# A hybrid GLA / mixture-of-experts step on one core: the router reads unnormalised tokens, with the second norm's scale in its weights

## The chip, the cores and the metric

One core of a Trainium2 chip runs the whole kernel as one program. The metric is the device time of one execution in microseconds (us). Times of before are the median of three runs; the profile is one further execution of the same program.

## The reference

One layer of a backbone, applied to 512 latent tokens and 128 context tokens of width D = 1024, all in fp32. What matters here comes after the mixer:

```
x      = x + gate1 * (concat(y_A, y_B) @ w_out)
h      = RMSNorm(x) * g_norm2 * (1 + scale2) + shift2
probs  = softmax(h @ w_router)            # 16 experts
gates, idx = top_k(probs per expert, C)   # 64 latent tokens, 16 context tokens per expert
y      = swiglu(h[idx] @ w_gate, h[idx] @ w_up) @ w_down * gates
x      = x + gate2 * scatter_add(y);  final RMSNorm
```

`scale2` and `shift2` are vectors over D, one pair for the latent tokens and one for the context tokens; RMSNorm(x) is x times one number per token.

## The kernel before

The tokens are five tiles of 128 rows: tiles 0 to 3 are latent, tile 4 is context. Every engine runs its own instruction queue in the order of the code and meets the others at semaphores. The kernel has three parts: the mixer (up to about 283 us), the stage that the change touches (283 to 374 us), and sixteen experts (374 us to the end).

The order on TensorE is written out by hand. `JOBS` is the list of TensorE jobs in the order in which they end; each ends with `end(ins, name)` and raises `job_done`. Four PSUM pairs of 128x1024 fp32 hold the results. `place_jobs` gives each job, in the order in which they claim a pair (`LATE` lists the order for this stage), the pair whose last job ends earliest, and `claim` makes TensorE wait until the readers of that pair's last job (`read_by`) are through. `result(eng, name)` makes another engine wait for a job's end.

The touched stage, for each tile t:

- `output_projection(t, half)` (L1897) multiplies the tile with one half of w_out, in three passes over high and low parts, 24 matmuls of 512 columns. Its inputs are split by ScalarE (`mixed_hi`, L904; `split_hi`, L726) and VectorE (`mixed_lo`, L1360; `split_lo`, L1126). Half 1 needs the splits of `wo1`, whose load is the last of the mixer's.
- VectorE multiplies by gate1 (L1426) and adds to x (L1429, `x2_ready`). ScalarE takes the sum of squares and its root (`second_norm`, L698 and L925). VectorE makes the reciprocal with one Newton step (`inverse_of`, L1068 to L1073) and the normalised rows `xr` (`normalise`, L1085).
- TensorE turns `xr` into columns (`turn_rows`, L1665, job `x2T`). ScalarE (`h2_turn`, L938) and VectorE (`high_chunks`, L1407) each copy four of the eight 128x128 blocks into `h2T` while they apply scale2 and shift2. TensorE multiplies by the router weights (`router`, L1910, job `lg`), 8 products in two passes each, 16 columns wide. VectorE copies the logits out (`router_row`, L1414).
- ScalarE's queue stores the rows `xr` to DRAM (`hn`, from which the experts gather) and x to the sum that the experts add to.

After tile 3's logits come the softmax of the latent tokens (L1447 to L1454, exponential on ScalarE, L962), the turn of the probabilities (`pT`, L1937 and L1939), its copy (L1459), eight rounds of top-8 on 48 rows of 256 (L1468 to L1473), the merge of the two halves (`merge_halves`, L1478 to L1484, `selr_ready`), and the turn of the indices (`ixT`, L1945). The index copy (L1496) lets GpSimd gather the first expert's 64 rows (L606); TensorE turns them (L1986) and expert 0 begins.

The context tile goes beside this: ScalarE copies its projection out of PSUM in halves (`ctx_half`, L959), GpSimd multiplies and adds (L589, L591, `x2c_ready`), ScalarE takes the square sum, GpSimd the root (L594 to L599, `rootc_ready`), ScalarE the normalised rows (L970, `xrc_ready`); then `x2T4`, eight copies on ScalarE, `lg4`, its own softmax and top-k. `keep_warm(name, n)` (L1962) puts 2n passes of filler matmuls in front of a job.

On SP's queue the experts' weights are loaded, 2 MB each, into nine slots (`load_rows`, L492). Loads 0 to 5 belong to expert 0, 6 to 11 to expert 1. Load 6 goes into the place of ring slot 4, where gate1's rows and one `h2T` buffer lie until then; it waits for `x2c_ready`. Load 7 waits until the context's sums are stored, load 8 for the last indices.

Of the kernel before, what the change touches and what calls it, by code (L numbers as in the profile page):

```python
# [26 lines left out]
P = 128  # L27
# [13 lines left out]
E = 16  # L41
# [59 lines left out]
def first_phase_jobs():  # L101

    jobs = ["prm"] + [f"xT{t}" for t in range(NT)] + ["mod0", "mod2", "modT0", "modT2"]
    jobs += ["mod1", "mod3", "modT1", "modT3", "q0", "q1", "k0", "alow", "k1", "la0", "la1"]
    jobs += ["v0", "v1", "mod4", "v2", "mod9", "v3", "v4", "ks0", "ks1", "modT4", "modT9", "la2"]
    jobs += ["xc0", "mod5", "xc1", "mod10", "xc2", "modT5", "xc3", "modT10", "ks2"]
    jobs += ["xv0", "la3", "mod6", "xv1", "mod11", "xv2", "modT6", "xv3", "modT11", "ks3"]
    jobs += ["og0", "mod7", "kv0", "kv1", "og1", "kv2", "kv3", "og2", "modT7", "kv4", "og3"]
    jobs += ["xb0", "mod8", "att0", "att1", "xb1", "modT8", "o0", "att2", "o1", "oT0", "att3", "xb2"]
    jobs += ["oT1", "o2", "att4", "o3", "oT2", "o4", "oT3", "xb3", "oT4", "g1_0", "g1_1"]  # L110
    jobs += ["wo0", "wo1", "x2T0", "wo2", "lg0", "x2T1", "lg1", "wo3", "x2T2", "x2T3", "lg2", "lg3", "pT", "wo4", "x2T4", "ixT", "lg4", "pTc", "ixTc", "pcT", "g2_0", "g2_1"]
    return jobs
# [5 lines left out]
OPENED = ["q0", "q1", "k0"]  # L118
LATE = ["wo0", "wo1", "wo2", "x2T0", "lg0", "x2T1", "wo3", "lg1", "x2T2", "wo4", "x2T3", "lg2", "lg3", "pT"]
HELD = {"q0": "modT3", "q1": "modT3", "k0": "modT3", "wo4": "pT"}  # L120
# [65 lines left out]
def build(nc, x_prompt, x_sample, s_fwd, s_bwd, c, c_ctx, w_mod, b_mod, g_norm1, g_norm2, w_in, w_conv, b_conv,  # L186
# [3 lines left out]
    with ctx:  # L190
# [9 lines left out]
        def small(name, shape, dt=F32):  # L200
# [27 lines left out]
        last = small("last", [P, 6, 2])  # L228
        logits = small("logits", [P, NT, E])
        w_router_sb = small("w_router_sb", [P, KC, E])  # L230

# [76 lines left out]
        pad_rows = at("pad_rows", RTK + 7680, [E, P])  # L308

        hn = nc.dram_tensor("hn", [T, D], F32, kind="Internal").ap()  # L310
        sum_l = nc.dram_tensor("sum_l", [T_LAT, D], F32, kind="Internal").ap()
# [11 lines left out]
            u_ready conv_mid conv_ready ya_ready og_act og_ready kv_ready state_step att_ready o_sq o_norm  # L323
            yb_ready g1_ready g2_ready wo_half wo_read x2_ready h2_low h2_high lg_ready exp_ready
            smax_ready probs_ready probsT_ready selr_ready idx_ready wo4_read x2c_ready rootc_ready xrc_ready xs_ctx xTc_done xTp_first xT_first state_out fin_state dve_chain act_chain
# [8 lines left out]
         u_ready, conv_mid, conv_ready, ya_ready, og_act, og_ready, kv_ready, state_step, att_ready, o_sq,  # L334
         o_norm, yb_ready, g1_ready, g2_ready, wo_half, wo_read, x2_ready, h2_low, h2_high, lg_ready,
         exp_ready, smax_ready, probs_ready, probsT_ready, selr_ready, idx_ready, wo4_read, x2c_ready, rootc_ready, xrc_ready, xs_ctx, xTc_done, xTp_first, xT_first, state_out, fin_state, dve_chain,
# [16 lines left out]
        for t in range(NT):  # L353
# [7 lines left out]
            read_by[f"lg{t}"] = [(lg_ready, t + 1)]  # L361
        read_by["wo4"] = [(wo4_read, 2)]
        read_by["pTc"] = [(probsT_ready, 2)]
        read_by["ixT"] = [(idx_ready, 1)]
# [67 lines left out]
        def _(sp):  # L432
# [76 lines left out]
            load_rows(5)  # L509
            sp.wait_ge(x2c_ready, 2)  # L510
            load_rows(6)
# [152 lines left out]
        def _(act):  # L664
# [268 lines left out]
            def h2_turn(t, half=0):  # L933
                pp = result(act, f"x2T{t}")
                if t >= 2:
                    act.wait_ge(job_done, job(f"lg{t - 2}") + 1)
                for k in range(KC // 2 * half, KC // 2 * half + KC // 2):
                    ins = a.activation(h2T[t % 2][:, k, :], pp[:, k * P:(k + 1) * P], ACT.Identity,  # L938
                                       bias=mod[:, 3 * KC + k, vec(t):vec(t) + 1],
                                       scale=scale2[:, k, vec(t):vec(t) + 1])  # L940
                ins.then_inc((h2_low, h2_high)[half], 1)

            act.wait_ge(scale_ready, 3)
            for t in range(NT - 1):
                if 1 <= t < NT - 2:
                    h2_turn(t - 1)
                if t + 2 < NT:
                    mixed_hi(t + 2)
                second_norm(t)
                if t == NT - 2:  # L950
                    h2_turn(t - 1)
                store_rows(t)
            h2_turn(NT - 2)

# [12 lines left out]
            act.wait_ge(x2c_ready, 2)  # L967
            square_sum(NT - 1)
            act.wait_ge(rootc_ready, 1)
            a.activation(xr[:, 0, :], x_sb[:, NT - 1, :], ACT.Copy, scale=rms[:, 5, NT - 1:NT]).then_inc(xrc_ready, 1)  # L970
            h2_turn(NT - 1)
            h2_turn(NT - 1, 1)
            act.dma_start(hn[tile(NT - 1), :], xr[:, 0, :]).then_inc(hn_out[0], 16)
# [61 lines left out]
        def _(dve):  # L1035
# [364 lines left out]
            dve.wait_ge(g1_ready, 2)  # L1400

            def high_chunks(t):
                pp = result(dve, f"x2T{t}")
                if t >= 2:
                    dve.wait_ge(job_done, job(f"lg{t - 2}") + 1)
                for k in range(KC // 2, KC):
                    ins = v.tensor_scalar(h2T[t % 2][:, k, :], pp[:, k * P:(k + 1) * P],  # L1407
                                          scale2[:, k, vec(t):vec(t) + 1], mod[:, 3 * KC + k, vec(t):vec(t) + 1],
                                          ALU.mult, ALU.add)
                ins.then_inc(h2_high, 1)  # L1410

            def router_row(t):
                pp = result(dve, f"lg{t}")
                v.tensor_copy(logits[:, t, :], pp[:, 0:E]).then_inc(lg_ready, 1)  # L1414

            dve.wait_ge(scale_ready, 3)
            for t in range(NT - 1):
                if t >= 2:
                    dve.wait_ge(hn_out[t % 2], 16 * (t // 2))
                    dve.wait_ge(job_done, job(f"x2T{t - 2}") + 1)  # L1420
                pp = pairs[PAIR[f"wo{t}"]]
                dve.wait_ge(x_in[t], 32)
                for half in range(2):
# [17 lines left out]
            router_row(NT - 2)  # L1441

# [179 lines left out]
        def _(pe):  # L1622
# [30 lines left out]
            def mod_turn(u):  # L1653
# [275 lines left out]
            router(3)  # L1929
            output_projection(4, 0, range(5, KC))  # L1930

# [181 lines left out]
```

## Time and profile before

| | |
|---|---|
| median of three runs | 935.1 us (935.05 to 936.36) |
| the profiled execution | 934.86 us |
| its span | 933.1 us |
| TensorE busy | 876.1 us (94%) |
| VectorE, ScalarE, GpSimd busy | 286.6, 229.1, 86.2 us |
| HBM | 292 GB/s over the span |

The profile is of one execution. Its span is the time from the first to the last instruction; the execution's own time is 1.8 us longer. A busy share is an average over three parts with different limits, so a change in one part is judged by what that part waits for last: the chain of waits follows the last instruction back to whatever released it. The granted clock is that of TensorE: 1.00 is 2.4 GHz, 0.50 is 1.2 GHz.

### The profile page before, as it was taken

To read this page: it belongs to the slowest core of one execution; us is meant where nothing else is said; L and a number is where in the kernel's file an instruction comes from. 1 tells how busy PE (TensorE), PEld (TensorE's weight loads), DVE (VectorE), ACT (ScalarE), POOL (GpSimd) and SP (SyncE) were. 2 spreads that over 40 slices of the span, in tenths; PEclk is the share of its full clock that TensorE was granted. 3 is DMA by queue.
4 is the path that set the end of the run, shared out by engine and by line. 5 is a ranking of instruction groups with operands and counts; after the bars stand their busy time and mean duration, and the time that the engine had idled before them with its cause. 6 is when DMAs were issued, how large, how long until landed. Compare 5 with 4: busy or idle time off the path is not lost.

```text
span 933.1 us, 14292 instructions
## 1 busy us (share of the span) xinstructions
PE 876.1 (94%) x6267; PEld 494.4 (53%) x6267; DVE 286.6 (31%) x589; ACT 229.1 (25%) x449; POOL 86.2 (9%) x87
## 2 busy tenths in 40 slices
PE   5798999999999995999999999999999999999994
PEld 4587889889897885333333333333333333333331
DVE  3455443668545645211011011101101101101215
ACT  5457343453224322211011011101101101101132
POOL 1000000000000012110110110011011011011013
PEclk9899999999999998999999999999999999999997
DMA  8914454552329239699999999999999999999973
GB/s 325 308 38 164 143 176 152 190 182 91 103 113 359 105 130 370 212 354 392 380 389 402 380 380 409 380 378 403 385 379 395 394 379 389 400 381 392 410 280 126
DMA packets 86180, 273.33 MB, mean 293 GB/s; under 512 B 6068, under 2 KB 9112, under 8 KB 86120
## 3 DMA queue, kind: packets, MB, share of 16 engines
q1 hardware_dynamic: 78376, 255.15, 71.3%
q0 software_dynamic: 6128, 11.87, 5.6%
q10 hardware_dynamic: 1616, 5.42, 1.5%
q8 instruction: 49, 0.80, 0.4%
q14 instruction: 11, 0.09, 0.0%
HBM read 257.94 MB, written 14.55 MB: 292 GB/s over the span
## 4 chain that ended last, share of the span: by engine, by line
PE 80%; DMA 7%; DVE 5%; ACT 4%; issue 2%; SPq 1%; POOL 1%; POOLq 0%; ACTq 0%; DVEq 0%
PE pair L2023 24%; PE pair L2040 12%; PE pair L1686 12%; PE pair L2063 11%; PE pair L2072 6%; PE pair L1897 5%; DMA p1w<-in_w_mod 4%; DMA p1w<-in_w_in 2%; PE pair L1722 2%; PE pair L1650 2%; DVE aT L1546 1%; DVE act_c L1544 1%; DMA p1w<-in_w_out 1%; ACT act_c L1009 1%; PE pair L1910 1%
## 5 line engine op out<-in xcount | busy, mean ns | idle before, releaser
L2023 PE MATMUL pair<-ring,xT 128*64 128x512 f32 x1024 | 225.3, 596 | 0.2 <-ACT xT L983 0.2
L2023 PEld LDWEIGHTS pair<-ring,xT 128*64 128x64 f32 x1024 | 72.2, 137 | 142.4 <-issue 142.3
L2063 PE MATMUL pair<-ring,aT 128*64 128x512 f32 x512 | 113.4, 595 | 1.1
L2040 PE MATMUL pair<-ring,xT 128*32 128x512 f32 x1024 | 113.2, 594 | 0.9 <-DVE xT L1533 0.9
L1005 ACT ACTIVATE act_l<-pair 128x512 f32<-128x512 f32 x16 | 9.6, 597 | 347.9 <-PE pair L2023 347.9
L1686 PE MATMUL pair<-hT_hi,w_hi 128*128 128x320 f32 x320 | 75.7, 318 | 5.8 <-DVE w_lo L1126 5.8
L1542 DVE TENSOR_TENSOR act_l<-act_l,pair 128x512 f32<-128x512 f32 x16 | 11.0, 687 | 207.8 <-ACT act_l L1005 207.8
L2040 PEld LDWEIGHTS pair<-ring,xT 128*32 128x32 f32 x1024 | 32.0, 110 | 79.7 <-issue 79.7
L1686 PE MATMUL pair<-hT_hi,w_lo 128*128 128x320 f32 x320 | 73.5, 311 | 0.0
L1686 PE MATMUL pair<-hT_lo,w_hi 128*128 128x320 f32 x320 | 73.4, 311 | 0.0
L2063 PEld LDWEIGHTS pair<-ring,aT 128*64 128x64 f32 x512 | 35.3, 137 | 68.8 <-issue 64.0
L625 POOL DMA_INDIRECT sum_l<-y_l,row_l x15 | 23.5, 1569 | 403.8 <-DVE y_l L1537 403.8
L1686 PEld LDWEIGHTS pair<-hT_hi,w_hi 128*128 128x128 f32 x320 | 53.5, 190 | 12.5 <-issue 11.6
L2072 PE MATMUL pair<-ring,aTc 128*32 128x256 f32 x1024 | 58.9, 381 | 0.0
L1686 PEld LDWEIGHTS pair<-hT_lo,w_hi 128*128 128x128 f32 x320 | 54.0, 189 | 0.0
L1686 PEld LDWEIGHTS pair<-hT_hi,w_lo 128*128 128x128 f32 x320 | 54.0, 190 | 0.0
L2072 PEld LDWEIGHTS pair<-ring,aTc 128*32 128x32 f32 x1024 | 31.5, 110 | 32.1 <-issue 13.0
L1544 DVE TENSOR_TENSOR act_c<-act_c,pair 64x512 f32<-64x512 f32 x16 | 11.0, 690 | 102.2 <-ACT act_c L1009 102.2
L1126 DVE TENSOR_TENSOR w_lo<-p1w,w_hi 128x1024 fp32r<-128x1024 f32 x24 | 29.0, 1223 | 42.0 <-ACT w_hi L726 41.8
L991 ACT ACTIVATE xT<-pair,mod,scale 128x64 f32<-128x64 f32 x120 | 37.1, 415 | 7.9 <-PE pair L1982 7.9
L1537 DVE SCALAR_TENSOR_TENSOR y_l<-pair,gain,gate_l 128x512 f32<-128x512 f32 x16 | 12.0, 750 | 74.8 <-PE pair L2063 74.8
L1897 PE MATMUL pair<-wo_hi,yT_hi 128*128 128x512 f32 x80 | 32.3, 404 | 1.4 <-DVE yT_lo L1360 1.4
(283 smaller groups left out, 972.4 us busy)
## 6 DMA issues: line engine op xcount, KB each, us to landing
ring<-in_w_gate SPq DMA_DIRECT2D x32, 2048.0 KB, 25.3
ring<-in_w_up SPq DMA_DIRECT2D x32, 2048.0 KB, 17.6
ring<-in_w_down SPq DMA_DIRECT2D x32, 2048.0 KB, 20.5
p1w<-in_w_mod SPq DMA_DIRECT2D x12, 2048.0 KB, 8.6
p1w<-in_w_in SPq DMA_DIRECT2D x6, 2048.0 KB, 7.9
x_sb<-in_x_sample SPq DMA_DIRECT2D x8, 512.0 KB, 4.8
p1w<-in_w_out SPq DMA_DIRECT2D x2, 2048.0 KB, 8.7
hn<-xr ACTq DMA_DIRECT2D x5, 512.0 KB, 2.7
```

The lines of the kernel that those rows point to most:

```text
L625: g.indirect_dma_start(rows_l, bass.IndirectOffsetOnAxis(ap=row_l[:, e:e + 1], axis=0), y_l[:, e % 2, :], None, compute_op=ALU.add).then_i ...
L991: ins = a.activation(xT[:, k % 2, kk, 0:CAP_L], xT_ps(kk)[:, 0:CAP_L], ACT.Identity, bias=mod[:, 3 * KC + kk, 0:1], scale=scale2[:, kk, 0:1])
L1126: v.tensor_tensor(w_lo[place][:, :, tile(j)], p1w[place][:, :, tile(j)], rounded(name)[:, :, tile(j)].bitcast(F32), ALU.subtract).then_inc ...
L1544: v.tensor_tensor(act_c[0:64, :], act_c[64:P, :], ctx_ps[64:P, :], ALU.mult).then_inc(act_c_ready, 1)
L1650: ins = mm(pp[g:g + 32, 0:512], silu_c[:, k, :], w[:, k, :], start=k < 4, stop=k >= 4)
L1686: ins = mm(pp[:, s * 512:s * 512 + HALF], w, h[:, s * HALF:(s + 1) * HALF], start=k == 0 and i == 0, stop=k == KC - 1 and i == 2)
L1722: ins = mm(pp[:, cols], h, w, start=k == 0 and i == 0, stop=k == KC - 1 and i == 2)
L1897: ins = mm(pp[:, half * 512:(half + 1) * 512], y, w, start=k == 0 and i == 0, stop=k == KC - 1 and i == 2)
L2023: ins = mm(ps[64 * n:64 * n + 64, :], xt[:, kk, 0:CAP_L], w[:, j, n * 512:(n + 1) * 512], start=kk == 0, stop=kk == KC - 1)
L2040: ins = mm(ctx_ps[32 * g:32 * g + 32, :], xt[:, kk, CAP_L:96], w[:, j, n * 512:(n + 1) * 512], start=kk == 0, stop=kk == KC - 1)
L2063: ins = mm(y_ps[0][r:r + 64, :], aT[:, j, 64 * fh:64 * fh + 64], wd[:, j, n * 512:(n + 1) * 512], start=fh == 0 and j == 0, stop=fh == 1 a ...
L2072: ins = mm(y_ps[1][32 * b:32 * b + 32, 0:256], aTc[:, j, 32 * fh:32 * fh + 32], down[fh][:, j, 256 * b:256 * b + 256], start=fh == 0 and j ...
```

## The change

The tokens are turned before they are normalised. `w_scaled` = w_router times scale2, one set for latent and one for context; the product of shift2 and w_router is one vector of 16 numbers for each of the two kinds (`shift_products`, job `rb`), which is spread over all 128 rows by a product with a broadcast column of the identity (`shift_spread`, job `rbT`). The logits become (x @ w_scaled) times the token's inverse root plus that vector. The normalised rows are still made and stored for the experts' gather. With it the order of the stages changes on TensorE, ScalarE and VectorE, and load 6 waits for `lg4`, since `w_scaled` lies in the slot that it fills. Semaphore declarations and buffer declarations are left out below.

```diff
-    jobs += ["wo0", "wo1", "x2T0", "wo2", "lg0", "x2T1", "lg1", "wo3", "x2T2", "x2T3", "lg2", "lg3", "pT", "wo4", "x2T4", "ixT", "lg4", "pTc", "ixTc", "pcT", "g2_0", "g2_1"]
+    jobs += ["rb", "rbT", "wo0", "wo1", "x2T0", "x2T1", "lg0", "wo2", "lg1", "x2T2", "wo3", "lg2", "x2T3", "lg3", "pT", "wo4", "x2T4", "ixT", "lg4", "pTc", "ixTc", "pcT", "g2_0", "g2_1"]
-LATE = ["wo0", "wo1", "wo2", "x2T0", "lg0", "x2T1", "wo3", "lg1", "x2T2", "wo4", "x2T3", "lg2", "lg3", "pT"]
+LATE = ["wo0", "rbT", "wo1", "x2T0", "wo2", "x2T1", "lg0", "lg1", "wo3", "x2T2", "lg2", "wo4", "x2T3", "lg3", "pT"]
...
@@ SP
-            sp.wait_ge(x2c_ready, 2)
+            sp.wait_ge(job_done, job("lg4") + 1)
             load_rows(6)
@@ ScalarE, h2_turn
-                for k in range(KC // 2 * half, KC // 2 * half + KC // 2):
-                    ins = a.activation(h2T[t % 2][:, k, :], pp[:, k * P:(k + 1) * P], ACT.Identity,
-                                       bias=mod[:, 3 * KC + k, vec(t):vec(t) + 1],
-                                       scale=scale2[:, k, vec(t):vec(t) + 1])
-                ins.then_inc((h2_low, h2_high)[half], 1)
+                rows = slice(KC // 2 * half, KC // 2 * half + KC // 2)
+                a.activation(h2T[t % 2][:, rows, :], pp[:, 512 * half:512 * half + 512].rearrange("p (k n) -> p k n", n=P),
+                             ACT.Copy).then_inc((h2_low, h2_high)[half], 1)
+
             for t in range(NT - 1):
-                if 1 <= t < NT - 2:
-                    h2_turn(t - 1)
+                second_norm(t)
                 if t + 2 < NT:
                     mixed_hi(t + 2)
-                second_norm(t)
-                if t == NT - 2:
-                    h2_turn(t - 1)
                 store_rows(t)
-            h2_turn(NT - 2)
+                h2_turn(t)
@@ ScalarE, context
             square_sum(NT - 1)
+            h2_turn(NT - 1)
+            h2_turn(NT - 1, 1)
             act.wait_ge(rootc_ready, 1)
             a.activation(xr[:, 0, :], x_sb[:, NT - 1, :], ACT.Copy, scale=rms[:, 5, NT - 1:NT]).then_inc(xrc_ready, 1)
-            h2_turn(NT - 1)
-            h2_turn(NT - 1, 1)
+            act.wait_ge(xrc_ready, 1)
@@ VectorE
             dve.wait_ge(g1_ready, 2)
+            dve.wait_ge(job_done, job("oT4") + 1)
+            dve.wait_ge(scale_ready, 3)
+            dve.wait_ge(decay_in, 144)
+            for i in range(2):
+                ins = v.tensor_tensor(w_scaled[:, :, i, :], w_router_sb[:, :, :],
+                                      scale2[:, :, i:i + 1].to_broadcast([P, KC, E]), ALU.mult)
+            ins.then_inc(wscaled_ready, 1)
+            pp = result(dve, "rb")
+            v.tensor_copy(shifted[:, :], pp[0:2, 0:E]).then_inc(rb_ready, 1)
...
-                for k in range(KC // 2, KC):
-                    ins = v.tensor_scalar(h2T[t % 2][:, k, :], pp[:, k * P:(k + 1) * P],
-                                          scale2[:, k, vec(t):vec(t) + 1], mod[:, 3 * KC + k, vec(t):vec(t) + 1],
-                                          ALU.mult, ALU.add)
-                ins.then_inc(h2_high, 1)
+                v.tensor_copy(h2T[t % 2][:, KC // 2:, :], pp[:, 512:1024].rearrange("p (k n) -> p k n", n=P)
+                              ).then_inc(h2_high, 1)
...
-                v.tensor_copy(logits[:, t, :], pp[:, 0:E]).then_inc(lg_ready, 1)
+                v.scalar_tensor_tensor(out=logits[:, t, :], in0=pp[:, 0:E], scalar=rms[:, 5, t:t + 1],
+                                       in1=shift_rows[:, vec(t), :], op0=ALU.mult, op1=ALU.add).then_inc(lg_ready, 1)
@@ VectorE, loop over tiles
-                if 1 <= t < NT - 1:
-                    high_chunks(t - 1)
+                if t == 0:
+                    pp = result(dve, "rbT")
+                    v.tensor_copy(shift_rows[:, :, :], pp[:, 0:2 * E].rearrange("p (v e) -> p v e", v=2)
+                                  ).then_inc(rbT_ready, 1)
                 if t + 2 < NT:
                     mixed_lo(t + 2)
+                if t == NT - 2:
+                    high_chunks(t)
                 dve.wait_ge(root_ready, t + 2)
                 inverse_of(rms, slice(t, t + 1), EPS)
                 normalise(t)
-                if t >= 2:
-                    router_row(t - 2)
-            high_chunks(NT - 2)
-            router_row(NT - 3)
+                if t < NT - 2:
+                    high_chunks(t)
+                if t:
+                    router_row(t - 1)
             router_row(NT - 2)
...
+            dve.wait_ge(rootc_ready, 1)
             router_row(NT - 1)
@@ TensorE
+            def turn_tile(t):
+                pe.wait_ge(*((x2_ready, 2 * t + 2) if t < NT - 1 else (x2c_ready, 2)))
+                turn_rows(f"x2T{t}", NT, x_sb[:, t])
+
+            def shift_products():
+                pe.wait_ge(mod_ready, 10)
+                pe.wait_ge(decay_in, 144)
+                pp = claim(pe, "rb")
+                for k in range(KC):
+                    ins = mm(pp[0:2, 0:E], mod[:, 3 * KC + k, :], w_router_sb[:, k, :], start=k == 0, stop=k == KC - 1)
+                end(ins, "rb")
+
+            def shift_spread():
+                pe.wait_ge(rb_ready, 1)
+                pp = claim(pe, "rbT")
+                for i in range(2):
+                    ins = mm(pp[:, i * E:(i + 1) * E], ident[0:2, i:i + 1].to_broadcast([2, P]), shifted[:, :],
+                             start=True, stop=True)
+                end(ins, "rbT")
...
-                    ins = mm(pp[:, 0:E], h2T[t % 2][:, k, :], w_router_sb[:, k, :], start=k == 0, stop=k == KC - 1)
+                    ins = mm(pp[:, 0:E], h2T[t % 2][:, k, :], w_scaled[:, k, vec(t), :], start=k == 0, stop=k == KC - 1)
...
+            shift_products()
             output_projection(0, 0)
+            shift_spread()
             output_projection(1, 0)
             output_projection(0, 1)
             output_projection(1, 1)
+            turn_tile(0)
             output_projection(2, 0)
-            turn_rows("x2T0", NT + 1, xr[:, 0])
+            turn_tile(1)
+            pe.wait_ge(wscaled_ready, 1)
+            router(0)
             output_projection(2, 1)
-            router(0)
-            turn_rows("x2T1", NT + 2, xr[:, 1])
+            router(1)
             output_projection(3, 0)
-            router(1)
+            turn_tile(2)
             output_projection(3, 1)
-            turn_rows("x2T2", NT + 3, xr[:, 0])
-            output_projection(4, 0, range(5))
-            turn_rows("x2T3", NT + 4, xr[:, 1])
             router(2)
+            output_projection(4, 0, range(1))
+            turn_tile(3)
+            output_projection(4, 0, range(1, 2))
             router(3)
-            output_projection(4, 0, range(5, KC))
+            output_projection(4, 0, range(2, KC))
...
             keep_warm("x2T4", 6)
-            pe.wait_ge(xrc_ready, 1)
-            turn_rows("x2T4", NT + 4, xr[:, 0])
+            turn_tile(4)
```

## Rows read from the trace of the kernel before

**Rows 1.** The page, the chain that ended last, by engine.

```profile
PE 80%; DMA 7%; DVE 5%; ACT 4%; issue 2%; SPq 1%; POOL 1%; POOLq 0%; ACTq 0%; DVEq 0%
```

**Rows 2.** The chain of the whole span: start us, us, what.

```profile
413.43 13.88 PE pair L2023 x64
...
447.15 13.88 PE pair L2023 x64
```

**Rows 3.** The same chain from the output projection to expert 0.

```profile
283.10 27.50 PE pair L1897 x120
...
316.96 1.69 PE pair L1910 x16
318.65 0.92 PE pair L1665 x8
...
338.02 3.55 PE pair L1910 x32
341.58 3.55 PE pair L1897 x9
...
355.08 1.16 ACT xr L698 x2
...
359.57 1.97 PE pair L1665 x8
361.54 2.30 PE pair L1962 x16
...
368.49 1.79 PE pair L1962 x16
...
372.62 0.60 PE pair L1986 x4
```

**Rows 4.** Timeline of VectorE: start us, us, engine, line, operation [idle before <-releaser].

```profile
282.96 0.69 DVE L1354 TENSOR_TENSOR yT<-pair,og_sb 128x512 f32<-128x512 f32 x1
...
288.60 4.63 DVE L1126 TENSOR_TENSOR w_lo<-p1w,wo_hi 128x1024 fp32r<-128x1024 f32 x4 [3.82 <-ACT wo_hi L726]
...
343.16 0.23 DVE L1454 TENSOR_TENSOR probs<-probs,smax 128x64 f32<-128x64 f32 x1
...
346.11 0.41 DVE L1459 COPY probs_half<-pair 48x256 f32<-48x256 f32 x1 [2.73 <-PE pair L1939]
...
358.54 0.21 DVE L1484 TENSOR_TENSOR selr<-merge 16x64 f32<-16x64 f32 x1
```

**Rows 5.** Timeline of TensorE: the first projection, tile 3's turn, the end of the last projection.

```profile
283.10 0.50 PE L1897 MATMUL pair<-wo_hi,yT_hi 128*128 128x512 f32 x1 [1.42 <-DVE yT_lo L1360]
...
336.93 1.09 PE L1665 MATMUL pair<-ident,xr 128*128 128x128 f32 x8 [0.30 <-DVE xr L1085]
...
351.57 1.50 PE L1962 MATMUL pair<-ident 128*128 128x128 f32 x12
```

**Rows 6.** Busy time by stretch: its length, each engine, then granted clock, DMA share, GB/s.

```profile
279.20:281.70 2.50, 2.48 (x23) 2.23 (x21) 1.83 (x2) 2.10 (x3) 0.00 (x0) 1.00 0.67 153
...
31.40:34.80 3.40, 3.40 (x13) 3.40 (x14) 3.39 (x4) 3.40 (x6) 0.00 (x0) 0.50 1.04 386
...
90.75:96.20 5.45, 5.45 (x25) 5.45 (x26) 3.46 (x3) 3.09 (x3) 0.00 (x0) 0.50 0.69 263
...
342.00:345.30 3.30, 3.30 (x10) 2.16 (x8) 0.96 (x5) 0.33 (x2) 0.00 (x0) 0.50 0.00 0
...
372.75:376.10 3.35, 3.19 (x14) 1.56 (x15) 0.00 (x0) 2.47 (x8) 0.00 (x0) 0.50 0.28 66
```

**Rows 7.** Timelines of GpSimd and of the DMA issues on ScalarE and SP.

```profile
364.50 1.23 POOL L606 DMA_INDIRECT xs<-hn,gather_idx  x1 [6.17 <-DVE gather_idx L1496]
...
362.11 0.46 ACTq L974 DMA_DIRECT2D sum_c<-x_sb  x1
...
355.08 0.37 SPq L492 DMA_DIRECT2D ring<-in_w_gate  x1
...
374.11 0.37 SPq L492 DMA_DIRECT2D ring<-in_w_up  x1
```

More of the change, by code:

```diff
@@ L229, in build @@
         logits = small("logits", [P, NT, E])
+        shifted = small("shifted", [2, E])
+        shift_rows = small("shift_rows", [P, 2, E])
         w_router_sb = small("w_router_sb", [P, KC, E])
@@ L308, in build @@
         pad_rows = at("pad_rows", RTK + 7680, [E, P])
+        w_scaled = at("w_scaled", R_KST + 8192, [P, KC, 2, E])
         hn = nc.dram_tensor("hn", [T, D], F32, kind="Internal").ap()
@@ L323, in build @@
             u_ready conv_mid conv_ready ya_ready og_act og_ready kv_ready state_step att_ready o_sq o_norm
-            yb_ready g1_ready g2_ready wo_half wo_read x2_ready h2_low h2_high lg_ready exp_ready
+            yb_ready g1_ready g2_ready wscaled_ready rb_ready rbT_ready wo_half wo_read x2_ready h2_low h2_high lg_ready exp_ready
             smax_ready probs_ready probsT_ready selr_ready idx_ready wo4_read x2c_ready rootc_ready xrc_ready xs_ctx xTc_done xTp_first xT_first state_out fin_state dve_chain act_chain
@@ L334, in build @@
          u_ready, conv_mid, conv_ready, ya_ready, og_act, og_ready, kv_ready, state_step, att_ready, o_sq,
-         o_norm, yb_ready, g1_ready, g2_ready, wo_half, wo_read, x2_ready, h2_low, h2_high, lg_ready,
+         o_norm, yb_ready, g1_ready, g2_ready, wscaled_ready, rb_ready, rbT_ready, wo_half, wo_read, x2_ready, h2_low, h2_high, lg_ready,
          exp_ready, smax_ready, probs_ready, probsT_ready, selr_ready, idx_ready, wo4_read, x2c_ready, rootc_ready, xrc_ready, xs_ctx, xTc_done, xTp_first, xT_first, state_out, fin_state, dve_chain,
@@ L362, in build @@
         read_by["wo4"] = [(wo4_read, 2)]
+        read_by["rb"] = [(rb_ready, 1)]
+        read_by["rbT"] = [(rbT_ready, 1)]
         read_by["pTc"] = [(probsT_ready, 2)]
@@ L936, in h2_turn @@
                     act.wait_ge(job_done, job(f"lg{t - 2}") + 1)
-                for k in range(KC // 2 * half, KC // 2 * half + KC // 2):
-                    ins = a.activation(h2T[t % 2][:, k, :], pp[:, k * P:(k + 1) * P], ACT.Identity,
-                                       bias=mod[:, 3 * KC + k, vec(t):vec(t) + 1],
-                                       scale=scale2[:, k, vec(t):vec(t) + 1])
-                ins.then_inc((h2_low, h2_high)[half], 1)
-            act.wait_ge(scale_ready, 3)
+                rows = slice(KC // 2 * half, KC // 2 * half + KC // 2)
+                a.activation(h2T[t % 2][:, rows, :], pp[:, 512 * half:512 * half + 512].rearrange("p (k n) -> p k n", n=P),
+                             ACT.Copy).then_inc((h2_low, h2_high)[half], 1)
             for t in range(NT - 1):
-                if 1 <= t < NT - 2:
-                    h2_turn(t - 1)
+                second_norm(t)
                 if t + 2 < NT:
                     mixed_hi(t + 2)
-                second_norm(t)
-                if t == NT - 2:
-                    h2_turn(t - 1)
                 store_rows(t)
-            h2_turn(NT - 2)
+                h2_turn(t)
             def ctx_half(half):
@@ L1405, in high_chunks @@
                     dve.wait_ge(job_done, job(f"lg{t - 2}") + 1)
-                for k in range(KC // 2, KC):
-                    ins = v.tensor_scalar(h2T[t % 2][:, k, :], pp[:, k * P:(k + 1) * P],
-                                          scale2[:, k, vec(t):vec(t) + 1], mod[:, 3 * KC + k, vec(t):vec(t) + 1],
-                                          ALU.mult, ALU.add)
-                ins.then_inc(h2_high, 1)
+                v.tensor_copy(h2T[t % 2][:, KC // 2:, :], pp[:, 512:1024].rearrange("p (k n) -> p k n", n=P)
+                              ).then_inc(h2_high, 1)
             def router_row(t):
                 pp = result(dve, f"lg{t}")
-                v.tensor_copy(logits[:, t, :], pp[:, 0:E]).then_inc(lg_ready, 1)
-            dve.wait_ge(scale_ready, 3)
+                v.scalar_tensor_tensor(out=logits[:, t, :], in0=pp[:, 0:E], scalar=rms[:, 5, t:t + 1],
+                                       in1=shift_rows[:, vec(t), :], op0=ALU.mult, op1=ALU.add).then_inc(lg_ready, 1)
             for t in range(NT - 1):
+                pp = pairs[PAIR[f"wo{t}"]]
+                dve.wait_ge(x_in[t], 32)
                 if t >= 2:
                     dve.wait_ge(hn_out[t % 2], 16 * (t // 2))
-                    dve.wait_ge(job_done, job(f"x2T{t - 2}") + 1)
-                pp = pairs[PAIR[f"wo{t}"]]
-                dve.wait_ge(x_in[t], 32)
                 for half in range(2):
```

## The prediction

> **What bounds the kernel now.** I first read the page's chain of waits: 80% of the span is TensorE work, 7% DMA, and only a few per cent are VectorE, ScalarE and waits [rows 1]. Then the same chain in order of time. From 413.43 us on it repeats the same pattern: one expert starts at 413.43, the next at 447.15, so 33.72 us each, with no DMA in the chain [rows 2]. The change touches nothing in that part. So the time moves by as much as the turn of expert 0's first rows moves, 372.62 us in this trace.
>
> Third, the chain of the stage in between, from the first output projection to expert 0 [rows 3]. TensorE is the bound from 283.10 to about 346 us: it waits only once, 0.30 us for the normalised tile 3, until 336.93 [rows 5]. From there two chains run beside each other and both end in the turn of the indices, `ixT`, which starts right behind the 2.30 us of filler that begins at 361.54, about 363.8. Chain (a) is VectorE's top-k: the transposed probabilities are copied at 346.11 and the merged indices are written at 358.54 to 358.76 [rows 4]. Chain (b) is the context tile: projection done 351.57 [rows 5], residual done 355.08, square sum, GpSimd's root, normalised rows, turn at 359.57 (1.97), filler 361.54 (2.30). Chain (b) ends 5 us after (a), so `ixT` waits for (b). Behind `ixT` come the index copy, the gather issued on GpSimd at 364.50 [rows 7], and its landing, which lets TensorE turn the first rows at 372.62 [rows 3]. The profiled execution took 934.86 us for a span of 933.1; I sum against it, and the median of the runs is 935.1, 0.24 more.
>
> **What the change removes.** The context turn no longer waits for the root and the normalised rows. Chain (b) becomes, counted from the copy at 346.11: projection end 351.57, so +5.46; residual done 3.5 us later (355.08), +8.97; the turn, 0.92 at full clock at 318.65 [rows 3] or 1.97 as now; filler, 1.79 as at 368.49 [rows 3] or 2.30. That is 11.7 to 13.3 us behind the copy. Chain (a) stays at 358.76 - 346.11 = 12.65, about 12.8 with the hand-over. Now `ixT` starts 17.7 us behind the copy. I take 12.85 after: **-4.85 us** (bounds -4.4 and -4.9, since below 12.8 chain (a) holds it). Top-k is late next.
>
> In the loop over tiles, the turns take rows before their normalisation. That removes the wait before 336.93 and its hand-over: **-0.35 us** (bounds -0.3 and -0.4).
>
> The eight scaled copies per tile become two plain ones of 128x512. They were already beside TensorE's matmuls; for all tiles but the last they still are. For tile 3 a copy must end while three matmuls (0.68 us) run, and an operation of VectorE on 128x512 is as long, 0.69 at 282.96 [rows 4]. Cost 0 to 0.1, taken as 0.
>
> **What it adds, and where.** (1) `rb`, sixteen passes with 2 columns of weights, stands in front of the first projection. TensorE is idle there for 1.42 us [rows 5]. Sixteen router passes, with 128 columns of weights, take 1.69 (316.96) [rows 3], an upper bound; together with the next item it is hidden. Cost 0.
>
> (2) Worked out from the order in which PSUM pairs are claimed: `rb` takes the pair of `xb3`, so `wo0` falls to the pair of `oT4` and must wait until VectorE has read that, 282.96 + 0.69 = 283.65 [rows 4], not 283.10. **+0.55 us** (bounds 0.5 and 0.7).
>
> (3) The large one. `shift_spread` stands on TensorE right behind the first half projection, and its first instruction waits for `rb_ready`. VectorE gives that only behind the four splits of `wo1`, which its queue has ahead: they run 288.60 to 293.23, themselves waiting for the last w_out load [rows 4]. Then come two multiplications of 128x128 with a broadcast operand. The nearest row is 128x64 in 0.23 (343.16) [rows 4]; I take 0.25 each. The copy of 2x16 is at most as long as that row, I take 0.2. So `rb_ready` comes at 293.23 + 0.5 + 0.2 + 0.05 = 294.0. The first half projection, started at 283.65, takes 27.50/5 = 5.50 [rows 3] and ends at 289.15. TensorE stands still for **+4.85 us** (bounds 4.6 and 5.3), although the next half projection needs nothing of this. Everything on TensorE's queue is behind that wait. Nothing later gives it back, as TensorE is the bound up to 346 us.
>
> (4) `rbT` itself: four passes into 128 columns, 0.11 each by the router rows, and up to twice that at the low clock: **+0.45 us** (0.4 to 0.9).
>
> (5) The clock. After the 2.3 us wait that ends at 372.62 the granted clock is 0.50 (1.2 GHz) until 376.1; elsewhere it was low with a busy TensorE for 3.4 us (31.4 to 34.8) and for 5.45 us (90.75 to 96.2) [rows 6]. Work in such a stretch runs at half speed, so it costs half its length. A standstill of 4.85 us is longer than the one at 372.62. I take 3.4 us, **+1.7 us** (bounds +0.9 and +2.7).
>
> (6) At 342.00 to 345.30 the clock is also 0.50 with TensorE fully busy [rows 6]. No standstill precedes it, but two routers in one piece, 3.55 us of 16-column passes (338.02) [rows 3]. The nine matmuls behind them took 3.55 us (341.58), where nine of the others take 2.06. The other routers come singly, 1.69 us (316.96), and the clock stays at 1.00 there. The change puts three matmuls, the turn of tile 3 and three more between the two routers, so I take this stretch away: half of 3.4, **-1.7 us** (bounds -1.7 and 0).
>
> The Trainium skill ("TensorE: Matmul & The Clock Gate", Part 4: PE-mode transpose) speaks against (6): it says that a transpose does not count as busy TensorE work in the way a matmul does, so the turn between the routers would not help. By it the low stretch would stay and the sum be 1.7 us larger. The row of 279.20 to 281.70, turns alone and the clock at 1.00, followed by a wait of 1.4 us without a fall [rows 6], rather speaks against it.
>
> (7) Edits with one answer, no cost. Scaling the router weights is in (3). VectorE's read of the logits adds a product to a 16-column copy. It reads a root that is finished earlier in its own queue, and for the context one that GpSimd finishes about 2 us after the square sum, ahead of `lg4`. The exponential's table load (now idle time before 342) moves behind the two stores of tile 3 on ScalarE and may delay the probabilities by 1 us; but the turn `pT` stands behind 18 matmuls, 4.1 us, which hide it.
>
> (8) DMA. Load 6 goes from 355.08 to after `lg4`, about 367; it is first used by expert 1 at 413.43, so some 20 us are left even at 25 us to landing. Load 7 waits for the context sums. Those are issued at 362.11 now [rows 7] and about 3 us later after, because the root comes behind the turn on ScalarE; load 7 goes from 374.11 to about 377, and load 8 waits for the indices anyway. Cost 0. On SP nothing queued behind load 6 is needed sooner.
>
> **Sum.** To the copy of `pT`: 0.55 + 4.85 + 0.45 + 1.7 - 0.35 - 1.7 = +5.5. From there to `ixT`: -4.85. Net +0.65. The gather's 8.1 us to TensorE (364.50 to 372.62) and expert 0 stay. 934.86 + 0.65 = 935.5, against the median of the runs 935.7 us. 0.2% is 1.9 us, about what a measurement of this kernel can tell from no change. So: a gain of 4.85 paid back by the standstill; the forecast is no measurable change.
>
> **Rivals.** A (slower): the clock is low for longer. Place: the last 18 matmuls of the context's first half, 4.1 us, directly behind the last router. Price: the 1.7 us of (6) do not go away, and up to 1.0 more if (5) is like the 5.45 us stretch: 937.4 to 938.4. It decides as soon as 1.3 us of it come true. For it: six us there hold only six full matmuls. Against: single routers never pulled the clock down.
>
> B (faster): the clock is kinder. The standstill costs no low stretch (-1.7) and expert 0 starts at full clock, since with an earlier `lg4` the fillers lie otherwise. The low stretch there has 2.3 us of expert 0 in it, worth 1.15: 932.9. For it: the fall came only at the very end of the 2.3 us wait. Against: 4.85 us is twice that.
>
> C (the standstill does not happen, because VectorE's read of `rb` is not behind the splits as I read the code): -4.85 and -1.7 more: 929.2. Both queues run in order, so little speaks for it.
>
> D (the first gather lands later): it is now issued together with the context's three stores (1.1 MB), which before were issued 2.4 us ahead, and load 6 joins them. Their bytes at about 400 GB/s are 2.8 us, an upper bound: 936.7 to 938.2. Against: it already needed 8.1 us beside loads and stores.
>
> **How the numbers follow.** Forecast (935.7, its own range 934.3 to 936.9) 50%; A 26%; B 12%; C 4%; D 8%, of which half within 0.2%.  Slower: 26 + 4 + 2 from the forecast's upper tail = 32%. Faster: 12 + 4 + 1 = 17%. Same: 51%. The range goes down to B's 932.9 and up to A's 938.5; beyond lie C and the ends of A and D together.
>
> **What would show it.** A wait of TensorE of 4 to 5 us at 289 for a VectorE copy (step 3), and none before the turn of tile 3; a granted clock of 0.50 behind it (5) and 1.00 at the context's matmuls (6); `ixT` 12.8 us behind the copy of `pT` and started by the merge (removal); the gather 8.1 us before the first rows. The prediction is wrong if the standstill is absent, if `ixT` still follows the context chain, or if experts take other than 33.72 us.

## The result

The changed kernel takes 941.95 us (median of three, 940.16 to 942.01) against 935.1. The ratio is 1.0062, 95% interval 1.0044 to 1.0079. In a second comparison it was 1.0075 (1.0049 to 1.0101). It is slower by 0.6 to 0.8%, and the forecast was 935.7, no change, with a range up to 938.5. The prediction was wrong.

The profiled execution took 940.16 us, 5.3 more than that of before. The page shows a chain of the same kind, so the cause is not a new bound but waits and speed inside one stage:

```profile
PE 81%; DMA 7%; DVE 6%; ACT 3%; issue 1%; SPq 1%; POOLq 0%; ACTq 0%; DVEq 0%
```

The chain of that execution in order of time (start us, us, what) answers to [rows 3]. A note for reading: this execution reached the stage 0.92 us earlier than the one of before (the turns of gate 1, right ahead of it, start at 278.85 and not 279.77). So 0.92 is added to each difference below.

```profile
290.96 1.22 DVE w_lo L1126
292.18 0.40 DVE w_scaled L1406 x2
292.71 1.03 PE pair L1688 x4
293.75 19.17 PE pair L1928 x72
...
341.07 1.69 PE pair L1941 x16
342.76 0.80 PE pair L1928 x3
343.56 0.89 PE pair L1696 x8
344.47 0.69 DVE h2T L1416
...
345.85 0.77 DVE xr L1085
346.63 0.33 ACTq L936
346.99 0.45 ACTq L937
347.55 0.60 ACT h2T L944
348.19 1.96 PE pair L1941 x16
350.15 5.81 PE pair L1928 x18
```

The reader sees two places where the chain leaves TensorE. The first is at 290 to 292.7: VectorE's last split, the two products of `w_scaled`, then `rbT` (L1688). The second is at 344.5 to 348.2. It goes from VectorE's copy (L1416) to its normalised rows (L1085), to two DMA issues on ScalarE's queue (L936, L937), to ScalarE's copy (L944), and only then to the router. TensorE's own timeline gives the two waits in brackets:

```profile
282.87 0.47 PE L1928 MATMUL pair<-wo_hi,yT_hi 128*128 128x512 f32 x1 [1.63 <-DVE yT L1354]
...
292.71 1.03 PE L1688 MATMUL pair<-shifted,ident 2*128 2x16 f32 x4 [4.14 <-DVE shifted L1410]
...
348.19 1.96 PE L1941 MATMUL pair<-w_scaled,h2T 128*128 128x16 f32 x16 [3.06 <-ACT h2T L944]
...
365.81 1.09 PE L1696 MATMUL pair<-ident,x_sb 128*128 128x128 f32 x8 [2.03 <-POOL x_sb L597]
...
369.51 0.23 PE L1980 MATMUL pair<-ident,selr 16*128 16x16 f32 x1 [0.82 <-DVE selr L1494]
...
379.09 0.68 PE L2020 MATMUL pair<-ident,xs 64*128 64x64 f32 x8 [0.41 <-issue]
```

And the busy time by stretch (length, PE, PEld, DVE, ACT, POOL, granted clock, DMA share, GB/s), which answers to [rows 6]:

```profile
292.70:299.10 6.40, 6.38 (x17) 5.19 (x18) 1.25 (x2) 0.00 (x0) 0.00 (x0) 0.50 1.03 412
...
345.20:348.10 2.90, 0.00 (x0) 0.00 (x0) 1.40 (x6) 0.56 (x1) 0.00 (x0) 1.00 0.23 90
350.50:353.80 3.30, 3.30 (x9) 2.55 (x9) 1.07 (x5) 0.26 (x1) 0.00 (x0) 0.50 0.00 0
```

The clock was at 0.50 (1.2 GHz) for 6.4 us behind the first wait, and for 3.3 us behind the second. That gives the account of the profiled execution:

| step | forecast us | measured us | from |
|---|---|---|---|
| `wo0` waits for another pair's reader | +0.55 | +0.69 | 282.87 and 0.92, against 283.10 |
| TensorE waits for `rb` | +4.85 | +4.14 | 4.14 in brackets |
| `rbT` | +0.45 | +1.03 | L1688 |
| low clock behind it | +1.7 | +2.7 | 72 matmuls in 19.17, at 5.50 per 24 they need 16.5 |
| wait before tile 3's turn | -0.35 | -0.35 | no bracket on the turn at 343.39 |
| router 3 waits for ScalarE's copy | 0 | +3.06 | 3.06 in brackets |
| low clock near the last routers | -1.7 | 0 | 3.3 us at 0.50, as before |
| sum to the copy of `pT` | +5.5 | +11.6 (the rows above: 11.3) | 356.76 + 0.92 - 346.11 |
| from there to `ixT` | -4.85 | -4.9 | 12.75 against 17.66 |
| gather to first turned rows | 0 | +0.7 | 8.84 against 8.12 |
| expert 0 and the rest | 0 | -1.2 | below |
| in all | +0.65 | +6.2, less 0.92 is 5.3 | spans |

The last-but-one row is rival B's second piece. Before, the clock was 0.50 over the first 2.3 us of expert 0 [rows 6]; here it was back at 1.00 by then:

```profile
380.00:384.00 4.00, 3.90 (x20) 1.53 (x22) 0.02 (x1) 2.03 (x7) 0.00 (x0) 1.00 1.04 415
```

This row differs from one execution to the next and cannot be put down to the change. In a second profile of the same changed kernel (943.88 us) expert 0 began at the low clock again: its first sixteen matmuls took 5.33 us, where they took 3.65 here and 4.80 in the profile of before.

```profile
382.37 5.33 PE L2057 MATMUL pair<-ring,xT 128*64 128x512 f32 x16 [0.34 <-ACT xT L983]
```

### The profile page after: what moved, and what is told of

Its sections match the earlier page's. It is cut to its first block, busy times and chain, and to the rows that moved or that the text cites. A ratio compares the mean times of both kernels' runs of the same rounds, so it can differ in the third digit from the quotient of the medians.

```text
span 938.4 us, 14310 instructions
## 1 busy us (share of the span) xinstructions
PE 881.4 (94%) x6287; PEld 499.5 (53%) x6287; DVE 284.8 (30%) x581; ACT 223.7 (24%) x431; POOL 86.2 (9%) x87
## 4 chain that ended last, share of the span: by engine, by line
PE 81%; DMA 7%; DVE 6%; ACT 3%; issue 1%; SPq 1%; POOLq 0%; ACTq 0%; DVEq 0%
PE pair L2057 24%; PE pair L1717 12%; PE pair L2074 12%; PE pair L2097 11%; PE pair L2106 6%; PE pair L1928 5%; DMA p1w<-in_w_mod 4%; DMA p1w<-in_w_in 2%; PE pair L1753 2%; PE pair L1661 2%; DVE aT L1557 1%; DVE act_c L1555 1%; PE pair L1941 1%; ACT act_c L1009 1%; DMA p1w<-in_w_out 1%
```

## The experiments

Theory T: the loss is made of the wait for `rb` with the low clock behind it, and of router 3's wait for a copy that stands behind the stores on ScalarE's queue; the context turn is a real gain under them. Rivals: the added work itself, the crowding of the routers, and the DMA loads that start later. Executions of one kernel differ by 7 to 8 us within a comparison (before: 932.7 to 941.5 over three of them, medians 936.6 to 937.3), so only ratios with their intervals are compared, and a profile is read for its waits, not for its total. "Points" are hundredths of that ratio to before; one is 9.4 us.

**The changed kernel again**

> The changed kernel again, beside the others on one chip. Measured before: 940.16 to 942.01 us against 935.1 (profiled execution 940.16, +5.3). Theory T (a standstill of TensorE for rb with a low clock behind it, plus a wait of the router of tile 3 for ScalarE): +5 to +7 us again. Theory D (the difference comes from DMA, load 6 or a later gather): the same total, but the gather would take clearly more than 8.1 us.

Measured: 942.83 us against 936.62, ratio 1.0075 (1.0049 to 1.0101). Behind the wait for `rb` (here 4.45 us) and behind router 3's wait (3.06 again) the clock is low at the same places in its profile; expert 0 is at the low clock too, which it was not in the first one. The gather landed after 8.5 us (before 8.0), so D has 0.5 us here, and 0.7 in the first profile.

**One half projection ahead of `shift_spread`**

```diff
             output_projection(0, 0)
-            shift_spread()
             output_projection(1, 0)
+            shift_spread()
```

`LATE` has `wo1` ahead of `rbT` with it.

> shift_spread stands one half projection later on TensorE, behind output_projection(1, 0) and not before it. T: VectorE is through with rb at 292.5 in the trace of the changed kernel and the half projection ends at about 293.9, so no wait is left. It takes away the wait (4.14 us), half of the low-clock stretch behind it (2.7) and half of rbT's 1.03 (it ran at the low clock): -7.3 us against the changed kernel, 934 to 935 us. The wait of router 3 (3.06 us, for ScalarE's copy) stays. Theory W (the cost is the added work, not where the wait stands): under 1 us of difference.

Measured: 936.45 us against 936.62, ratio 0.9999 (0.9983 to 1.0016). That is 0.76 points below the changed kernel of the same comparison, 7 us where 7.3 were expected. W falls: the same work is there. The profiled execution was the slowest of its ten and shows that the new place is only just late enough. There VectorE's copy of `rb` came 1.83 us too late, as TensorE's timeline shows:

```profile
297.58 0.77 PE L1688 MATMUL pair<-shifted,ident 2*128 2x16 f32 x4 [1.83 <-DVE shifted L1410]
...
346.14 3.60 PE L1941 MATMUL pair<-w_scaled,h2T 128*128 128x16 f32 x16 [3.06 <-ACT h2T L944]
```

It came late because the last load of w_out did: VectorE stood idle for 6.81 us before the splits, where it was 3.7 to 4.0 in the other profiles of the changed kernel. In the profile with both edits the same place has no wait. The second row is the other fault, untouched: the same 3.06 us, and the router itself took 3.60 instead of 1.9, because here the clock fell directly behind the wait.

**VectorE's block ahead of the splits, TensorE untouched**

```diff
+            dve.wait_ge(job_done, job("oT4") + 1)
+            dve.wait_ge(scale_ready, 3)
...
+            v.tensor_copy(shifted[:, :], pp[0:2, 0:E]).then_inc(rb_ready, 1)
             for j in range(4):
                 split_lo("wo1", j)
...
-            dve.wait_ge(job_done, job("oT4") + 1)
-            dve.wait_ge(scale_ready, 3)
...
-            v.tensor_copy(shifted[:, :], pp[0:2, 0:E]).then_inc(rb_ready, 1)
```

> The changed kernel with TensorE's order untouched, but VectorE's block (scaled weights, copy of rb) stands ahead of the four splits of wo1 in its queue, where VectorE is idle for 3.7 us. T: rb_ready comes at about 284.6, so TensorE does not wait; the wait of router 3 stays. Against the changed kernel -7 us, like the first edit: ratio to before about 0.999 to 1.001. Theory P (the place on TensorE matters by itself, rbT splits the projections or the pairs fall worse): less than half of that.

Measured: 935.79 us against 936.66, ratio 0.9996 (0.9978 to 1.0014), as expected. On VectorE (start us, us, operation) the block ends at 286.8, with 3.3 us still idle behind it:

```profile
286.21 0.49 DVE L1400 TENSOR_TENSOR w_scaled<-w_router_sb,scale 128x128 f32<-128x128 f32 x2
286.62 0.15 DVE L1404 COPY shifted<-pair 2x16 f32<-2x16 f32 x1
290.07 4.63 DVE L1126 TENSOR_TENSOR w_lo<-p1w,wo_hi 128x1024 fp32r<-128x1024 f32 x4 [3.30 <-ACT wo_hi L732]
```

TensorE passes `rbT` at 290.93 without a wait, and it takes 0.61 us there and not 1.03. P falls. So the cost came from the place in VectorE's queue, and either end of the pair mends it.

**The same wait alone, in the kernel before**

```diff
             output_projection(0, 0)
+            pe.wait_ge(wlo_ready, len(SPLITS))
             output_projection(1, 0)
```

> The kernel before with one line more: behind the first half projection TensorE waits for the last split of wo1 (VectorE, 293.23 us in the trace of before), as it does in the changed kernel through rb. Nothing else of the change. T: a standstill of 4.6 us, then a low clock for one or two stretches (3.4 to 5.4 us busy, half of it lost, 1.7 to 2.7), none of it given back: +6.3 to +7.3 us against before. Theory G (later waits of the stage absorb it, so that other parts of the change made the time): clearly less than 4 us.

Measured: 942.33 us against 936.66, ratio 1.0071 (1.0048 to 1.0095), so 4.5 to 8.9 us. The wait in its profile is 4.28 us. The clock is 0.50 from 290.3 to 293.8, so for 2.9 us of work behind the wait, which costs 1.4: 5.7 us together, below the 6.3 to 7.3 expected but inside the measured interval. G falls: one line of waiting, without any other part of the change, makes the kernel as slow as the whole change does. Nothing in the stage gives the wait back. First the row of TensorE's timeline with the wait in brackets, then the stretch behind it in the view by stretch:

```profile
290.92 0.80 PE L1897 MATMUL pair<-wo_hi,yT_hi 128*128 128x512 f32 x1 [4.28 <-DVE w_lo L1126]
```

```profile
290.30:293.80 3.50, 2.88 (x7) 2.33 (x8) 1.86 (x3) 0.00 (x0) 0.00 (x0) 0.51 1.02 410
```

**The turn's copy ahead of the stores on ScalarE**

```diff
-                store_rows(t)
                 h2_turn(t)
+                store_rows(t)
```

> On ScalarE h2_turn(t) stands ahead of store_rows(t) in the loop over tiles. T: router 3 waited until 348.19 for a copy of 0.60 us that ScalarE began only after VectorE's root and normalised rows (346.6) and two DMA issues. The copy can begin at 344.5, so the wait of 3.06 us goes: -3.0 us. If the low-clock stretch at 350.4 to 353.8 came from this wait, it goes too (-1.7), together -4.7: 936 to 939 us. Theory C (routers 2 and 3 so close together lower the clock anyway): only -3.0, with the granted clock at 0.50 behind router 3 still.

Measured: 936.71 us against 936.62, ratio 1.0008 (0.9987 to 1.0029), 0.67 points or 6 us below the changed kernel, where 3.0 or 4.7 were expected; with the two intervals the difference is 3 to 9 us, so 4.7 fits and 3.0 hardly. The 3.06 us wait is down to 0.13, and in the view by stretch the clock stays at 1.00 through both routers and the 18 matmuls behind them:

```profile
341.80:348.00 6.20, 6.07 (x48) 5.43 (x47) 3.55 (x10) 2.04 (x4) 0.00 (x0) 1.00 0.00 0
348.00:352.20 4.20, 4.20 (x20) 3.23 (x19) 1.28 (x6) 1.54 (x2) 0.00 (x0) 1.00 0.63 250
```

C falls: the crowding of the routers, with one turn and six matmuls between them, does not lower the clock. The low stretch came with the wait. It is there in all four profiles that have the wait (3.4 us long in two, 6.8 in the other two), and in none of the five that lack it. Where it is 6.8 us long it costs about 3.3 us and not 1.7, which may be why the edit brought more than expected. This profile also has a low stretch that no edit explains: 286.2 to 289.6, inside the first half projection, behind an idle time of 1.63 us that all profiles of the changed kernel have. It made that projection longer, so the wait for `rb` is only 2.46 us there.

**Both edits**

> Both edits. T: they add up, -7.3 -3.0 and perhaps -1.7 against the changed kernel: 929 to 931.5 us, so faster than the kernel before by 4 to 6 us, since the context turn ahead of its root is worth 4.9 us that nothing pays back any more. Theory W: no faster than before.

Measured: 930.15 us against 936.62, ratio 0.9936 (0.9903 to 0.9969), as T expected: 1.4 points below the changed kernel, and 0.3 to 1.0% faster than the kernel before. Its chain has TensorE alone from the first output projection to the turn of the probabilities; this is the part with the last two routers:

```profile
335.42 1.69 PE pair L1941 x16
337.11 0.80 PE pair L1928 x3
337.91 0.87 PE pair L1696 x8
338.78 0.70 PE pair L1928 x3
339.48 0.13 issue
339.61 1.93 PE pair L1941 x16
341.54 4.19 PE pair L1928 x18
```

**Both edits, the context turn behind its normalised rows again**

```diff
+                if t == NT - 1:
+                    pe.wait_ge(xrc_ready, 1)
                 turn_rows(f"x2T{t}", NT, x_sb[:, t])
```

and on ScalarE the two `h2_turn(NT - 1)` stand behind the normalised rows.

> The kernel with both edits (930.15 us against 936.62 in the last comparison), but the context tile's turn waits for its normalised rows again and ScalarE copies it behind them, as before the change. T: this alone is the change's gain, 4.4 to 4.9 us, so ratio to before about 0.998 to 1.000. Theory N (the gain is fewer and plainer copies on ScalarE and VectorE, or the wait before tile 3's turn): within 1 us of the kernel with both edits, 0.993 to 0.995.

Measured: 933.26 us against 936.66, ratio 0.9970 (0.9951 to 0.9988). Neither expectation holds alone. Against both edits it lost 0.34 points, 3.2 us, with intervals that overlap, so the size is uncertain. The profile suggests why it is under 4.9. `ixT` came 18.84 us behind the copy of `pT`, against 12.76 with both edits: the whole gain was undone there, and 1.7 us more, as the fillers before `ixT` ran at the low clock (3.61 us for 1.95). But the first gather landed sooner, from its issue:

```profile
DMA to landing us min/median/max: 4.3/4.3/4.3
```

With both edits it is:

```profile
DMA to landing us min/median/max: 8.3/8.3/8.3
```

From `ixT` to the first turned rows it was 5.8 us and not 9.1. So of the 6.1 us that `ixT` lost, 3.3 came back, and 2.8 are left. An `ixT` that comes later meets less DMA work under way (load 5 had landed by then); some of what its early start wins is lost again in the landing.

**Load 6 later in the kernel before**

```diff
-            sp.wait_ge(x2c_ready, 2)
+            sp.wait_ge(job_done, job("lg4") + 1)
             load_rows(6)
```

> The kernel before with load 6 held back until lg4, as in the changed one. T: no effect, within 0.1% of before, since the weights are first used some 40 us later. Theory D (DMA work that starts later is missing later): +1 to +3 us.

Measured: 934.33 us against 936.66, ratio 0.9975 (0.9957 to 0.9993). Both expectations missed: it is faster by 0.7 to 4.0 us. The first gather landed after 5.5 us and not 8.0, and from `ixT` to the first turned rows it was 6.5 us and not 8.9. So this part of the change, which I had at nothing, was a gain by itself in the kernel before. That it comes through the landing is likely but not shown: in its profile expert 0 also began at the full clock (1.2 us), and the last run below speaks against it. In the changed kernel, where `ixT` is earlier against the loads and load 5 is still under way, the gather landed no sooner (8.8 and 8.5 us).

**Holding more loads**

With both edits, load 6 also waits for the first gather's landing:

> The kernel with both edits, and load 6 waits for the first gather's landing as well. Holding load 6 until lg4 made the kernel before 2.3 us faster, where the gather then took 4.4 us instead of 8.1. Theory Q (the gather is late because weight loads are under way; the later any of them starts, the sooner it lands): here loads 4 and 5 are still ahead of it, so a gain of 0 to 2 us against both edits. Theory S (it is load 6 alone that counts): 3 to 4 us.

Measured: 930.85 us against 937.28, ratio 0.9936 (0.9915 to 0.9957), the same as both edits. (The 4.4 us in the expectation is 5.5, as above.) The gather landed after 7.7 us instead of 8.3. S falls here: load 5 is what it meets, as load 4 had landed 0.8 us before its issue.

With both edits, loads 4, 5 and 6 wait for it:

> Both edits, and loads 4, 5 and 6 wait for the first gather's landing. They are first used some 25 us later. Q: nothing but the context's stores is beside the gather, which lands after 3 to 5 us and not 8.4: -3.5 to -5 us against both edits, 0.988 to 0.990 of before. If the late loads are missing at expert 0's second half, TensorE waits there for a DMA and the gain is lost.

Measured: 932.86 us against 937.28, ratio 0.9959 (0.9940 to 0.9978), not faster than both edits. The gather did land after 5.8 us, and expert 0 began 1.6 us sooner after the first output projection than with both edits (83.4 us against 85.0). The list of TensorE's waits shows who pays: it waits for a weight load (us in total, times, longest us), which neither the profile of before nor that of both edits has.

```profile
PE pair L2058 <- DMA ring<-in_w_up: 3.7, 2, 3.5
```

The wait is not at expert 0's second half, as the expectation had it, but some 450 us later, and the clock is low behind it (821.6 to 825.1):

```profile
821.40 8.78 PE L2058 MATMUL pair<-ring,xT 128*64 128x512 f32 x32 [3.48 <-DMA ring<-in_w_up]
```

The experts keep the DMA engines busy without a pause (share 1.03 at 413 to 447 us and again at 780 to 814 us of this profile), so loads that had started late (4 and 5 by 14 us, 6 by 5 us, against both edits) were missed some thirteen experts later. From expert 0 on this execution took 6.1 us more than the one with both edits.

The kernel before with the same three loads held:

> The kernel before with loads 4, 5 and 6 held until the first gather has landed, nothing else. Q: -3 to -5 us against before (0.995 to 0.997), all of it between the gather's issue and the first turned rows. If the gain of the kernel with load 6 held alone was only a lucky clock, no change here.

Measured: 937.85 us against 937.28, ratio 1.0005 (0.9989 to 1.0021). The gather landed after 4.1 us, 3.9 sooner than before, and the kernel is not faster: Q falls, and the result is the one expected if the gain with load 6 alone had been a lucky clock. In this profile the sooner landing brought little, as TensorE's fillers, at a low clock, ended after it; the turn of the first rows starts behind them without idle time:

```profile
372.20 1.95 PE L1963 MATMUL pair<-ident 128*128 128x128 f32 x16
374.08 0.71 PE L1987 MATMUL pair<-ident,xs 64*128 64x64 f32 x8
```

And it has two waits that the profile of before lacks, both far behind the stage: for a weight load at 826 us, and in the last expert for VectorE's `act_c` (before: 0.85 us), which ScalarE's part of `act_c` held up: it stood behind square sums of rows that landed late (ScalarE waited 5.05 us for them, 2.21 before). Behind the second wait the clock is low for 6.8 us.

```profile
826.03 7.09 PE L2024 MATMUL pair<-ring,xT 128*64 128x512 f32 x32 [0.74 <-DMA ring<-in_w_up]
911.57 1.12 PE L2052 MATMUL pair<-ident,act_c 128*128 128x128 f32 x4 [3.14 <-DVE act_c L1545]
```

So holding one load 13 us longer paid in one comparison, holding three for 16 to 19 did not. Why the first paid stays open: the sooner landing is one reason, a clock that fell kindly in ten executions the other.

## Why the prediction was wrong

By its own steps:

- **Removal, -4.85: right.** `ixT` started 12.75 us behind the copy of `pT`, held by the merge (0.82 <-DVE selr), as the text had it.
- **(1), (2): right.** `rb` was hidden; the wait for the other pair's reader cost 0.69 for 0.55.
- **(3), the standstill: right in place and cause.** 4.14 us for 4.85, because VectorE was through 0.4 us earlier than I had reckoned and the half projection ended 0.3 later. The two edits of the first pair and the wait put into the kernel before all confirm it.
- **(4) and (5): mis-sized.** `rbT` took 1.03 us at the low clock, for 0.45 (and 0.61 at full clock in the profiles where it did not wait). The low clock cost 2.7 us, the upper bound given, where I took 1.7 from the shorter of two stretches.
- **The eight copies: this is the step that failed.** The text says "For tile 3 a copy must end while three matmuls (0.68 us) run" and puts the cost at 0 to 0.1, taken as 0. It measured 3.06. The text looked at how long the copy is, not at what stands ahead of it in ScalarE's queue. There `store_rows(3)` waits for VectorE's root and the normalised rows and then issues two DMAs; the copy starts 3 us after its data. In the kernel before, the stores were ahead as well, but the turn itself needed the normalised rows, so nothing was lost by that order: ScalarE had issued both by 337.7 and still waited 1.36 us for the turn. The change took the dependence away on TensorE and left it in the order of the queue. It cost 3.06 us of TensorE's time, and the low clock of the next step stood behind it.
- **(6), -1.7: failed as a consequence.** I expected the low stretch to go because the routers are split. It stayed, but for another reason than rival A's: behind the 3.06 us wait. Without the wait, with the same order of routers, it is gone (the clock 1.00 from 341.8 to 352.2 us in the profile of the turn-first edit). The Trainium skill ("TensorE: Matmul & The Clock Gate", Part 4: PE-mode transpose) says that a transpose does not count as busy in the way a matmul does, and by it the stretch would have stayed. It did stay, but these runs do not support that as the cause, since a turn stands between the routers with the wait and without it.
- **(8), load 6, 0: not nothing by itself.** In the kernel before it is worth 0.7 to 4.0 us. I had taken the gather as 8.1 us whatever is under way; it landed after 4.1 to 8.8. In the changed kernel itself no such gain is seen.
- **Rivals.** The measured time is beyond A. Both of A's terms are in the account with its prices (1.7 for the stretch that stayed, 1.0 for the longer one); its reason for the first was wrong, and the 3.06 us that carried the time beyond it stood in no rival. B's second piece came true in the first profile (-1.2) and not in the second, so it was luck; its first did not come. C did not happen. D gave 0.5 to 0.7.

The sum to `ixT` missed by 6.0 us in the profiled execution: 3.06 for the copy, 1.7 for (6), 1.0 for (5), 0.6 for (4), -0.7 for (3), +0.1 for (2), and 0.25 unassigned. The two other executions that took 942 are 1.8 us above the profiled one. They have no profile; in that of the changed kernel again (943.88 us) expert 0's first matmuls at the low clock account for 1.7.

## What to carry to other kernels

When a data dependence is taken away, walk through every in-order queue once more for the instructions that still stand ahead: the copy that lost its dependence waited behind the stores that kept theirs. A small new product belongs, on both ends, where its inputs are long ready: 4 us of waiting of TensorE cost about 6 with the low clock behind them, and moving either the reader or the writer by one place brought all of it back. Two faults can hide a gain: each edit alone only reached the kernel before, and both together were 0.6% faster than it. And a stream of loads without a pause passes a delay on: look for its wait far behind the place of the edit.

## What the runs showed of the hardware

The first gather of 64 rows took 4.1 to 5.8 us to land where loads 4 and 5 had landed or were not yet issued when it started, or landed within 0.5 us, and 7.7 to 8.8 where a weight load was under way during all or nearly all of it. Waits of TensorE of 3.06 to 4.45 us in the touched stage were each followed by a granted clock of 0.50, in every profile that had one; it stayed so for 3.4 or 6.8 us. Between 2.8 and 6.7 us of that fell on work, so a wait cost some 1.4 to 3.4 us more than its length, and the same wait of 3.06 us cost differently from one execution to the next. Shorter waits went either way: one of 1.83 us had a low clock behind it, one of 2.05 had none. In the experts' DMA stream, at a share of 1.03, loads that had started 14 to 19 us late were still missed 450 us later.
